# Value projection moved from ahead of the attention into its loop, in a hybrid decoder layer

## The diff under test

The key tiles come first, then the query tiles. The keys are transposed between the query tiles and copied by ScalarE into `vtok`, from which they are stored; `kout` and the stage barriers on both sides of "rotary" are gone. The value tiles leave the projection: the tile of each head is cut into pieces of 9, 21 and 18 matmuls that are issued between the steps of the attention one head ahead of its use, with its evacuation on VectorE, its transposes, and its copy on ScalarE in the steps behind. The splits of its weights go into the steps as well. The value tile takes PSUM banks 6 and 7, so transposed attention has one bank where it had two, and the output product one instead of two. The copies of the mask move ahead of the key panels on ScalarE. The weights of the first value tiles are loaded ahead of the last stores of keys. The cache pages take their buffers in another order, since three of the five lie over the weight buffers. The diff, cut to its core:

```diff
+        KROWS = {2: (0, 1), 3: (2,), 4: (3,), 5: (4,), 6: (5,)}
...
-        SLOTS = [i % 5 for i in range(13)] + [3, 4, 0]
+        SLOTS = [3, 0, 1, 2, 4] * 3 + [3]
...
+        def step(h, i):
+
+            return ITEMS.index((h, i))
+
+        V_PARTS = {-1: ((0, 0, 3),), 0: ((0, 3, DT), (1, 0, 2)), 1: ((1, 2, DT),)}
+
+        def v_at(g):
+
+            at_ = [step(h, 0) if h else 1 for h in range(HD)]
+            return [(h, g - at_[h]) for h in range(HD) if -1 <= g - at_[h] <= 2]
+
+        def split_at(g):
+
+            return [h for h in range(2, HD) if g == step(h - 1, 1)]
+
+        V_STORES = ((0, 4), (4, 3), (7, 1))
 
...
+            for n in range(2 * DT):
+                p, t, _ = rotated(n)
+                load(sp, p, t // 2, t % 2)
+                if n >= 2:
+                    exchange(n - 2)
+                if n >= DT + 4:
+                    store_k(n - DT - 4)
+            for h in range(2):
+                load(sp, p_v, 0, h)
+            for h in range(2):
+                exchange(2 * DT - 2 + h)
+            for i in (4, 5):
+                store_k(i)
+            for h in range(2, 4):
+                load(sp, p_v, h // 2, h % 2)
...
+            for h in range(4, HD - 1):
+                load(sp, p_v, h // 2, h % 2)
             for i, (is_v, b) in enumerate(PAGES):
+                if i == 1:
+                    store_v(0)
+                    load(sp, p_v, HD // 2 - 1, 1)
+                    for s in range(2):
+                        sp.wait_ge(lo_done[s], p_v.before + p_v.n)
+                if i == 2:
+                    sp.wait_ge(mm_done[0], p_v.before + p_v.n)
+                if i == 3:
+                    store_v(1)
+                    sp.wait_ge(mm_done[1], p_v.before + p_v.n)
+                if i == 4:
+                    store_v(2)
...
-            pair(p_q, (xn, xn))
-            pair(p_kv, (xn, xn))
-            end(pe, pe_stage)
-
-            pe.wait_ge(rot_ready, 2 * DT)
-            pe.wait_ge(evac[0], p_kv.ev0 + p_kv.n)
-            for n, (kind, i) in enumerate(ROTARY, first_job["rotary"]):
-                if ring_bank(n) == 2 or kind == "v":
-                    pe.wait_ge(evac[1], p_kv.ev0 + p_kv.n)
-                ring_free(pe, n)
-                (t0, nt), tile = BLOCKS[i], 2 * DT if kind == "v" else DT
-                transpose8(n, lambda f: qkv[:, tile + f, t0:t0 + nt], nt)
...
+            pair(p_k, (xn, xn))
...
+            def k_rows(i):
+
+                t0, nt = BLOCKS[i]
+                b = krows_bank(i)
+                if i == 0:
+                    pe.wait_ge(rot_ready, DT)
+                if i >= 2:
+                    ring_done(pe, kr(i - 2))
+                for f in range(DT):
+                    mm = transpose(ps[0:nt, b + f // 4, 128 * (f % 4):128 * (f % 4) + 128], qkv[:, DT + f, t0:t0 + nt], 128)
+                mm.then_inc(ring_full, 1)
+
+            for t in range(DT):
+                pe.wait_ge(evac[t % 2], t // 2 + p_q.ev0)
+                product(pe, p_q, t // 2, t % 2, 2 * (t % 2), xn_hi, xn_lo)
+                for i in KROWS.get(t, ()):
+                    k_rows(i)
+
+            def v_part(h, half, k0, k1):
+
+                if half == 0 and k0 == 0:
+                    pe.wait_ge(lo_done[h % 2], p_v.before + h // 2 + 1)
+                    if h >= 1:
+                        more(pe, vtok_ready, h)
+                cols = slice(half * H2, half * H2 + H2)
+                for k in range(k0, k1):
+                    for a, (w, x) in enumerate(((w_hi, xn_hi), (w_hi, xn_lo), (w_lo, xn_hi))):
+                        mm = pe.matmul(ps[:, 6 + half, 0:H2], w[h % 2][:, k, :], x[:, k, cols],
+                                       start=k == 0 and a == 0, stop=k == DT - 1 and a == 2)
+                if half == 1 and k1 == DT:
+                    mm.then_inc(mm_done[h % 2], 1)
+
+            def v_rows(h):
+
+                pe.wait_ge(evac[h % 2], p_v.ev0 + h // 2 + 1)
+                for blk, (t0, nt) in enumerate(BLOCKS):
+                    c0 = 128 * (blk % 4)
+                    mm = transpose(ps[0:nt, 6 + blk // 4, c0:c0 + 128], t2[h % 2][:, t0:t0 + nt], 128)
+                mm.then_inc(vt_full.sem, 1)
+
+            def between(g):
+
+                for h, n in v_at(g):
+                    if n == 2:
+                        v_rows(h)
+                        continue
+                    for half, k0, k1 in V_PARTS[n]:
+                        v_part(h, half, k0, k1)
+
+            ring_done(pe, kr(5))
...
-                    banks_free(b)
+                    pe.wait_ge(evac[g], p_v.ev0)
...
+                if i == 0:
+                    pe.wait_ge(rot_ready, DT + h + 1)
...
-                if g >= 2:
-                    pe.wait_ge(at_ready, g - 1)
-                elif g == 0:
-                    banks_free(4)
+                if g >= 1:
+                    pe.wait_ge(at_ready, g)
...
+                if i == 0:
+                    more(pe, vtok_ready, h + 1)
+                if i % 2 == 0 and g >= 1:
+                    pe.wait_ge(o_ready, 2 * h + i // 2)
...
-                c0 = (q0 + 256) % 512
...
-                    mm = pe.matmul(ps[:, 6 + i // 2, c0:c0 + nq], vtok[:, j, 128 * h:128 * h + 128],
+                    mm = pe.matmul(ps[:, 5, c0:c0 + nq], vtok[:, j, 128 * h:128 * h + 128],
...
+                between(g)
...
-            end(act, act_stage)
-
             copy(ident_m[:, :], ident).then_inc(mask_ready.sem, 1)
             copy(neg_m[:, :], con[:, C_NEG:C_NEG + 128]).then_inc(mask_ready.sem, 1)
+            plain(p_k)
+            for t in range(DT):
+                split_hi(act, *((p_q, t // 2 + 1) if t + 2 < DT else (p_v, 0)), t % 2)
+                for i in KROWS.get(t, ()):
+                    nt = BLOCKS[i][1]
+                    act.wait_ge(ring_full, kr(i) + 1)
+                    copy(vtok[0:nt, i, :], wide(krows_bank(i), nt, D)).then_inc(ring_act, 1)
+
             act.activation(small[0:1, 60:61], con[0:1, 0:1], ACT.Exp)
-            for blk, (_, nt) in enumerate(BLOCKS):
-                b = ring_wait(act, first_job["rotary"] + ROTARY.index(("v", blk)))
-                copy(vtok[0:nt, blk, :], wide(b, nt, D)).then_inc(ring_act, 1)
-            end(act, act_stage)
+
+            def v_copy(h):
+
+                more(act, vt_full, h + 1)
+                if h == 0:
+                    act.wait_ge(st_k, 16 * len(BLOCKS))
+                cols = slice(128 * h, 128 * h + 128)
+                copy(vtok[:, 0:4, cols], ps[:, 6, :].rearrange("p (b n) -> p b n", b=4))
+                copy(vtok[0:32, 4:6, cols], ps[0:32, 7, 0:256].rearrange("p (b n) -> p b n", b=2)).then_inc(vtok_ready.sem, 1)
...
+                for h in split_at(g):
+                    split_hi(act, p_v, h // 2, h % 2)
...
+            for n in range(2 * DT):
+                p, t, i = rotated(n)
+                j, s = t // 2, t % 2
+                v.wait_ge(mm_done[s], j + (p.before + 1))
+                if p is p_q:
+                    v.scalar_tensor_tensor(tok(qkv[:, i, :], p), two(2 * s, p), DHD ** -0.5, tok(rn, p),
+                                           ALU.mult, ALU.mult).then_inc(evac[s], 1)
+                else:
+                    v.tensor_tensor(tok(qkv[:, i, :]), two(2 * s), tok(rn), ALU.mult).then_inc(evac[s], 1)
+                if j + 1 < p.n:
+                    split_lo(v, p, j + 1, s)
+                else:
+                    split_lo(v, p.next, 0, s)
+                if n >= 1:
+                    rope(n - 1)
+            v.wait_ge(rot_ready, DT)
+            v.tensor_copy(own_k, qkv[:, DT:2 * DT, NP_:T]).then_inc(own_ready.sem, 1)
+            rope(2 * DT - 1)
+
+            def v_out(h):
+
+                v.wait_ge(mm_done[h % 2], p_v.before + h // 2 + 1)
+                if h >= 2:
+                    more(v, vt_full, h - 1)
+                v.tensor_tensor(tok(t2[h % 2]), two(6), tok(rn), ALU.mult).then_inc(evac[h % 2], 1)
...
+                for h_, n in v_at(g):
+                    if n == 2:
+                        v_out(h_)
...
+                if g == 2:
+                    sample_queries()
+                for h_ in split_at(g):
+                    split_lo(v, p_v, h_ // 2, h_ % 2)
```

More of the change, by code:

```diff
@@ L260, in build @@
         assert 8 * NP_ * 4 + HD * 32 * 4 <= TB4
-        tails = at("tails", [128, 2, 5, 64], f32, slots + 24576)
-        ident_m = at("ident_m", [128, 128], bf16, slots + 24576 + 2560)
-        neg_m = at("neg_m", [128, 128], bf16, slots + 24576 + 2560 + 512)
+        gaps = [slots + 4 * KD * 512 + DT * 512, slots + 5 * KD * 512 + DT * 512]
+        tails = [at(f"tails{i}", [128, 5, 64], f32, gaps[i]) for i in range(2)]
+        ident_m = at("ident_m", [128, 128], bf16, gaps[0] + 1280)
+        neg_m = at("neg_m", [128, 128], bf16, gaps[1] + 1280)
+        assert 1280 + 256 <= (KD - DT) * 512
         Qh = at("Qh", [128, NB, HD, 8], f32, R - 256 - 3 * T * 4 + 4 * (PAST + NS) * 4)
@@ L403, in build @@
```

(97 more changed lines are left out.)

35 lines of the change are left out of this document (18 added, 17 removed).

## The program it belongs to

```python
xm, om, i_pre, f_pre, qd, kd, vd, g_a, g_b = split_columns(h @ w_in)
...
qd = partial_rope(qd.reshape(B, T, NH_D, 2, DH_D), pos)
kd = partial_rope(kd.reshape(B, T, NH_D, 2, DH_D), pos)
vd = vd.reshape(B, T, NH_D, DV_D)
...
s = jnp.einsum("bqhmd,bkhmd->bhmqk", q, k) * (DH_D ** -0.5)
s = jnp.where(k_pos[None, :] <= q_pos[:, None], s, -jnp.inf)
p = jax.nn.softmax(s, axis=-1)
a = p[:, :, 0] - lam * p[:, :, 1]
o = jnp.einsum("bhqk,bkhv->bqhv", a, v)
```

## Baseline

| what | value |
|---|---|
| time, median of 3 runs | 1613.79 us (1613.22 to 1616.24) |
| profiled execution: its time / its span | 1615.87 us / 1614.1 us |
| TensorE busy | 1570.3 us (97%) |
| TensorE weight loads busy (PEld) | 1488.0 us (92%) |
| VectorE busy (DVE) | 1019.3 us (63%) |
| ScalarE busy (ACT) | 687.2 us (43%) |
| chain that ended last | PE 85%, DVE 6%, ACT 4%, issue 2%, DMA 2% |

### Its profile

How to read it: one execution, slowest core, us unless ns; L and a number is a source line. 1 busy time by engine, 2 the same in 40 slices (tenths; PEclk the granted TensorE clock), 3 DMA queues, 4 the chain that set the end, 5 groups by cost and what they waited for, 6 DMA issues and landing times.

```text
span 1614.1 us, 29927 instructions
## 1 busy us (share of the span) xinstructions
PE 1570.3 (97%) x12266; PEld 1488.0 (92%) x12266; DVE 1019.3 (63%) x1675; ACT 687.2 (43%) x1125; POOL 4.5 (0%) x20
## 2 busy tenths in 40 slices
PE   8899999999999999999999999999998999999998
PEld 8899999999988678999999966779998999999997
DVE  5988888433682455733346689674458888886333
ACT  5555455222332445521211258572246555555222
POOL 0000000000000000000000000000000000000000
PEclk9999999999999999999999999999999999999999
DMA  6233333322352661233433250553322333323321
GB/s 151 79 105 101 83 105 84 104 76 79 90 179 57 207 197 48 78 92 91 149 99 96 70 193 27 199 168 91 91 78 79 105 105 105 105 79 109 90 79 67
DMA packets 247117, 169.22 MB, mean 105 GB/s; under 512 B 8382, under 2 KB 229811, under 8 KB 246746
## 3 DMA queue, kind: packets, MB, share of 16 engines
q1 hardware_dynamic: 246712, 167.04, 35.6%
q10 hardware_dynamic: 290, 0.57, 0.1%
HBM read 147.73 MB, written 18.71 MB: 103 GB/s over the span
## 4 chain that ended last, share of the span: by engine, by line
PE 85%; DVE 6%; ACT 4%; issue 2%; DMA 2%; SPq 0%; DVEq 0%; ACTq 0%
PE ps L469 41%; PE ps L1011 25%; PE ps L967 3%; PE ps L1360 2%; PE ps L1324 1%; PE ps L1511 1%; PE ps L1409 1%; PE ps L1154 1%; PE ps L1203 1%; PE ps L1636 1%; PE ps L1566 1%; DVE small L3192 1%; PE ps L1680 1%; DMA xtok<-in_x_sample 1%; ACT w_hi L436 1%
## 5 line engine op out<-in xcount | busy, mean ns | idle before, releaser
L436 ACT ACTIVATE w_hi<-raw 128x1024 fp32r<-128x1024 f32 (+1 forms) x110 | 126.6, 1152 | 411.8 <-PE ps L469 395.5
L469 PE MATMUL ps<-xn_hi,w_hi 128*128 128x272 f32 (+1 forms) x848 | 245.7, 290 | 0.7 <-issue 0.7
L469 PE MATMUL ps<-xn_hi,w_lo 128*128 128x272 f32 (+1 forms) x848 | 246.1, 290 | 0.0
L469 PE MATMUL ps<-xn_lo,w_hi 128*128 128x272 f32 (+1 forms) x848 | 245.1, 289 | 0.0
L440 DVE TENSOR_TENSOR w_lo<-raw,w_hi 128x1024 fp32r<-128x1024 f32 (+1 forms) x110 | 147.3, 1340 | 154.9 <-ACT w_hi L436 154.7
L469 PE MATMUL ps<-h_hi,w_hi 128*128 128x280 f32 (+1 forms) x572 | 166.1, 290 | 0.0
L469 PE MATMUL ps<-h_hi,w_lo 128*128 128x280 f32 (+1 forms) x572 | 165.8, 290 | 0.0
L469 PE MATMUL ps<-h_lo,w_hi 128*128 128x280 f32 (+1 forms) x572 | 165.2, 289 | 0.0
L469 PEld LDWEIGHTS ps<-xn_hi,w_hi 128*128 128x128 f32 x848 | 159.8, 188 | 1.5 <-issue 1.3
L469 PEld LDWEIGHTS ps<-xn_hi,w_lo 128*128 128x128 f32 x848 | 159.7, 188 | 0.0
L469 PEld LDWEIGHTS ps<-xn_lo,w_hi 128*128 128x128 f32 x848 | 159.3, 188 | 0.0
(11 more groups left out here) (517 smaller groups left out, 3870.1 us busy)
## 6 DMA issues: line engine op xcount, KB each, us to landing
raw<-in_w_in SPq DMA_DIRECT2D x55, 512.0 KB, 3.9
rawg<-in_ffn_w_gate SPq DMA_DIRECT2D x44, 512.0 KB, 4.1
rawu<-in_ffn_w_up SPq DMA_DIRECT2D x44, 512.0 KB, 5.3
raw<-in_ffn_w_down SPq DMA_DIRECT2D x32, 704.0 KB, 4.6
pages<-in_cache_k SPq DMA_DIRECT2D x16, 512.0 KB, 4.3
pages<-in_cache_v SPq DMA_DIRECT2D x16, 512.0 KB, 4.6
Cb<-in_state_C SPq DMA_DIRECT2D x24, 256.0 KB, 4.1
out<-Cb SPq DMA_DIRECT2D x24, 256.0 KB, 2.2
```

What stands on the lines that cost most here:

```text
L436: act.activation(w_hi[s][:, 0:p.nk, :], raw[s][:, 0:p.nk, :], ACT.Copy).then_inc(hi_done[s], 1)
L469: mm = pe.matmul(ps[:, bank + half, 0:p.half], w[s][:, k, :], x[:, i, cols], start=first and k == 0 and a == 0, stop=last and k == p.nk - ...
```

## On the chip

Run time stayed within half a per cent, up by 0.19%.

The changed kernel takes 1616.82 us (median of 22 executions, 1614.57 to 1621.22), the kernel before, measured beside it, 1614.03 us (1612.77 to 1616.24): the ratio is 1.0019, with a 95% interval of 1.0013 to 1.0024. A change that was forecast to gain 5.5 us costs 2.8 us. The forecast time was 1608.3 us, its range 1600 to 1616. The profiled execution took 1614.85 us, at the low end of the spread, so the profile shows the work and its waits, but not a typical time.

What follows compares the result with a forecast made beforehand. The prediction took the attention's step loop as bound by VectorE and TensorE together. Gains of 11 us of waiting, less 5 to 6 us coming back, made about 5.5 us: 1608.3 us, range 1600 to 1616.

Steps and rivals of the forecast that it cites:

- 11 us of waiting to be gained: Rotary stage and attention: waiting that the change could remove, put at 11 us with the stage barriers.
- The first term: Rotary stage: 2.5 us of waiting, for stores from two buffers, to be gained.
- The other two: Attention: 4.1 us in which TensorE is idle, and part of 8.1 us of idle score weight loads, to be gained.
- The strongest way to the other side: Attention: TensorE truly full, only rotary's 2.5 us gained, single banks and delayed transposes cost 6 us; about 1617 us.
- The wait at the start: Start of the attention: the first maximum stands behind the last query rotation on VectorE, about 3 us of waiting.
- Delayed value transposes: Attention loop, six heads: value evacuation stands behind splits on VectorE, delaying its transposes by about 0.4 us a head.
- the drain: End of the attention: no value work left to fill it; part of the 5 to 6 us that come back.

## Review

### Why the prediction was wrong

**What happened.** The main cause: TensorE had next to nothing to fill in the attention loop, so the value tiles cost there what they cost in front of it, and moving them uncovered a wait at the loop's start. The times below "at equal clock" are spans of many executions, read at one mean granted clock (0.996) from a straight line of span against clock for each kernel; the errors are 0.1 to 0.3 us.

Three effects add up. First, doing without the rotary stage, in which key rows waited for stores from two buffers, gains about 2 us: with the keys first and their rows between the query tiles, but value tiles whole in front of an unchanged loop, the kernel took 1613.1 us against 1614.3 us for the kernel before, and 2.4 us less at equal clock. Second, putting the value tiles into the loop, in pieces and with single banks, costs 3.3 us at equal clock, most of it at the start: TensorE waits 2.8 us for the first exponential there, since VectorE still rotates the last queries, which it did beneath the value tiles before. With two value tiles back in front, where they cover that rotation, and six still in pieces (VectorE's copies of the sample queries went ahead of the loop with them), the kernel took 1614.8 us where the whole change took 1616.3, which is 2.5 of the 3.3 us at equal clock; TensorE idled for 4.6 us up to the sample stage there, and for 6.3 us in the changed kernel. Third, the executions of the changed kernel run at a lower mean granted clock, 0.9951 against 0.9967; at about 1.1 us for 0.001 that is 1.7 us. Together the spans of the changed kernel are 2.6 us longer in the mean: 0.9 us at equal clock, in the work and its waits, and 1.7 us that go with the clock.

**The step that failed: 11 us of waiting to be gained.** The prediction took 2.5 us from the rotary stage, the 4.1 us in which TensorE idled in the attention, and part of the 8.1 us in which weight loads of the scores stood idle, "since a full TensorE lets exponentials be ready early". The first term held: 2.4 us at equal clock, of which one trace of either kernel shows some 1.5 us as less idling of TensorE. The other two, the larger part of the 11 us, gave nothing. A head of the loop takes 14.72 us with its value pieces inside, and 6.84 + 7.95 = 14.79 us with tile and steps apart, so the pieces found 0.07 us a head to fill. Of the 4.1 us of idling, 2.6 us lay at the two ends of the loop, where it fills and drains; inside it there were only five waits of 0.3 us. The idle time of the score weight loads did fall, from 8.1 to 3.6 us, but 32 score matmuls of 512 columns took 9.0 us in both kernels: that idle time was not on TensorE's path. In the changed kernel TensorE idles for 5.8 us in the attention: 2.8 at the start, 1.6 at the end, 1.1 in two waits for value evacuations, and the rest in shorter gaps.

**The strongest way to the other side: its premise came true, its price did not.** The prediction named a TensorE that is truly full in the attention, so that only the rotary stage is gained while single banks and delayed value transposes cost 6 us: 1617 us. TensorE was full, but those costs show as 1.4 us of waiting for the single output bank and 1.1 us for value evacuations. What made up the rest was the wait at the start, which that sum left out, and the lower clock, which it did not count either. That the measured 1616.8 us meets its 1617 us is in part luck. The hint was in the rows of before: 65.92 us of work in 70.0 us, in a loop where no wait of TensorE was longer than 0.6 us.

**The wait at the start: right.** Forecast 3 us behind the last rotation; measured 2.8 us, and in a second trace of the changed kernel 0.6 us more for the first value evacuation. The last rotation also had to wait for a DMA that exchanges the halves of its tile, which landed 0.1 us after VectorE came free. The wait could not be mended by the order on TensorE alone: with one more value piece issued ahead of it, the wait for the first exponential fell to 0.5 us, the one for that evacuation rose to 2.5 us, and the time was 1618.2 us.

**Delayed value transposes, 0.4 us in each of six heads, and the drain: small.** The waits long enough to be listed were two of 0.5 us. At the end of the attention TensorE idled for 1.6 us, against 1.1 us before.

**What the prediction left out: the clock.** It took the granted clock as a constant. Two traces of the same changed kernel show one stretch at 1.2 GHz in the attention each, behind the idle start in one (18 matmuls took 4.05 us there, 2.32 us elsewhere) and behind the idle stretch of 1.4 us at the end in the other. The trace of the kernel before has one at the end of its attention too. The Trainium skill, page "TensorE: Matmul & The Clock Gate", section "HAM oscillation — how this bites in real kernels", says of a kernel whose TensorE waits for transfers between bursts of matmuls that the next burst then starts at the lower clock. The traces agree where they show a drop, with 1.7 us of cost in that burst; but each of the two has both idle stretches, and a drop behind only one of them.

**Open.** Where the additional drops of a typical execution lie was not shown: the two traces of the changed kernel are of executions with mean clocks of 0.996 and 0.997, and have no more drops than the one of the kernel before. Filling the idle start with useless matmuls left the mean clock at 0.9957 and the time at 1616.6 us, so it isn't that stretch alone. Kernels with value pieces in the loop, or with single banks, averaged 0.9950 to 0.9957, and the two with the loop as it was 0.9967 and 0.9963, with errors of up to 0.0006 each; no run shows why. Nor did the pieces run with two banks, so what is left of the 3.3 us beside the start, 0.8 us, has no cause shown.

### What to carry to other kernels

Before moving matmuls into a loop to fill its waits, add up what the loop and the moved work take apart, and see where the idle time stands: here TensorE was busy for 94% of the attention and never waited over 0.6 us, most of its idle time lay at the two ends, and there was nothing to fill. Ask also what the moved work was covering where it stood; here it covered the last query rotation, and two tiles left in place kept that cover. When a difference is under 0.3%, compare mean granted clocks of many executions before explaining it by the trace of one.

### What the runs showed of the hardware that was not expected

The span of one kernel varied by up to 6.6 us between executions of the same kernel on one core (1612.8 to 1619.4 us for the changed kernel), and most of that went with the mean granted clock, 0.998 to 0.992. The nine traces tell what the mean clock counts. Apart from the last microseconds of the program, the one with a mean of 0.998 shows no drop to 1.2 GHz, the three with 0.997 show one each, the four with 0.996 two, and the one with 0.994 three. So the means of 0.9951 and 0.9967 differ by one to two drops in an execution (an estimate from these counts), and a drop over busy matmuls cost 1.7 us. Their places differ from execution to execution of the same program: near its beginning, at the start or the end of the attention, in the sample stage, each time behind a stretch in which TensorE had idled. A bank of PSUM less can be free or dear by what stands between its uses: with one output bank in place of two, output copies cost one wait of 1.4 us with value pieces in the loop, and 5.9 us without them.
